# Twelve merge-gate projections as six Strassen pairs, and the recurrence's projection at the end

## The diff under test

Of the 16 gate jobs, four (the first two of each gate) stay as they are. The other twelve become six pairs: the weights of two jobs (256 output channels) by all 1088 tokens are taken as a 2 x 2 block product, with halves of the output channels (128), of the inner dimension (512) and of the tokens (544), in Winograd's form of Strassen's method: seven block products instead of eight. One block product is 2 banks x 4 channel tiles x 3 = 24 matmuls of 272 columns. Four sums of token blocks are formed and split once, four sums of weight blocks are formed for each pair, and five sums join the products. All six pairs, of both gates, run straight behind the recurrence, and all gates go to DRAM. The recurrence's output waits in DRAM too; its output projection moves behind branch B's, to the end, and gates and recurrence output are read back after the heads.

```diff
-N_LRU, N_MIXA, N_GLA = 0, 2 * KT, 4 * KT
+N_LRU, N_GA = 0, 2 * KT
+N_GLA = N_GA + 2
 N_GB = N_GLA + 6 * HEADS
-N_YB = N_GB + 8
-
+N_YB = N_GB + 2
+N_YA = N_YB + KT
+N_END = N_YA + KT
+
+
+HT = NTOK // 2
+HP = HT // 2
+KH = KT // 2
+FORMS = ("A11", "S2", "S1", "S3", "A12", "A22", "S4")
+NF = len(FORMS)
+SUMS = ("S1", "S2", "S3", "S4")
+PLAIN = ("A11", "A12", "A22")
+GATE_PAIRS = [("a", 2), ("a", 4), ("a", 6), ("b", 2), ("b", 4), ("b", 6)]
+NP = len(GATE_PAIRS)
+C_SUM = {name: n + 1 for n, name in enumerate(("U2", "U3", "C22", "C21", "C12"))}
+C_GATE = {name: n + 1 for n, name in enumerate(("P1", "C22", "C11", "C21", "C12"))}
+T1, T3, T2, T4 = range(4)
+REGION = (1, 2, 3, 0)
+T_LO = (T2, T1, T3, T4)
...
+        acc = {"X": (ps[:, 4:6, 0:HP], (4, 5)), "Y": (ps[:, 0:2, 0:HP], (0, 1)), "Z": (ps[:, 2:4, 0:HP], (2, 3))}
+        PRODUCT = (("X", None, 0, True), ("Y", T2, None, True), ("Z", T1, None, True), ("Y", T3, None, False),
+                   ("X", None, 1, False), ("Y", T4, None, False), ("Z", None, 2, False))
...
+            sp.wait_ge(s["lo_ok"], N_GA + 2)
+            load_pair(0)
+            store_hz(KT - 2, "hz_late")
+            store_hz(KT - 1, "hz_late")
+            for i in range(2):
+                sp.wait_ge(s["ga_done"], i + 1)
+                sp.dma_start(gates["a"][i], gtile[:, i, :]).then_inc(s["ga_out"], 16)
+            sp.wait_ge(s["t_lo"], 4)
+            load_pair(1)
+            for p in range(NP):
+                sp.wait_ge(s["fa_lo"], 3 * p + 3)
+                sp.wait_ge(s["w_sum"], 4 * p + 4)
+                if p + 2 < NP:
+                    load_pair(p + 2)
+                elif p % 2 == 0:
+                    for c, col in ((0, COL_Q), (1, COL_K)):
+                        sp.dma_start(raw[:, c], w_in[:, :, col:col + P]).then_inc(s_raw[c], 16)
+                sp.wait_ge(s["c_gate"], 5 * p + C_GATE["C21"])
+                store_pair(p, 1)
+                sp.wait_ge(s["c_gate"], 5 * p + C_GATE["C12"])
+                store_pair(p, 0)
...
+            sp.wait_ge(s["hz_out"], 16 * (KT - 2))
+            sp.wait_ge(s["hz_late"], 32)
+            sp.wait_ge(s["ga_out"], 32)
+            for sm in c_out:
+                sp.wait_ge(sm, 16 * NP)
+            sp.wait_ge(s["job_done"], N_YB)
+            for i in range(2, KT):
+                sp.wait_ge(s["act_lo"], i + 1)
+                sp.dma_start(keep[:, i, 0:NTOK], gates["b"][i][:, 0:NTOK]).then_inc(s["back_in"], 16)
+            for i in range(KT):
+                sp.dma_start(hzs[:, i, 1, :], hz_dram[i]).then_inc(s["back_in"], 16)
+            for j in range(2):
+                sp.dma_start(mal[:, j, 0:NTOK], gates["a"][j][:, 0:NTOK]).then_inc(mal_in[j], 16)
+            with sp.Fori(1, KT // 2) as i:
                 for j in range(2):
-                    load(2 * i + (N_GB + j), (N_GB + j) % 2, w_in[:, :, bass.ds(i * 2 * P + (COL_GB + j * P), P)])
-            sp.wait_ge(s["ma_out"], 16 * KT)
-            with sp.Fori(0, KT // 2) as i:
+                    load(2 * i + (N_YB + j), j, w_go_v[:, :, bass.ds(i * 2 * P + j * P, P)])
...
+            def x_block(slot, k, n):
+
+                ks, cols = slice(k * KH, (k + 1) * KH), slice(n * HT, (n + 1) * HT)
+                pool.tensor_tensor(tsum[:, slot], xn[:, 0, ks, cols].bitcast(F32), xn[:, 1, ks, cols].bitcast(F32), ALU.add).then_inc(s["x_sum"], 1)
+
+            def form_lo(f):
+
+                pool.wait_ge(s["f_hi"], f + 1)
+                pool.tensor_tensor(wlo[form_slot(f)], weights_of(f), whi[form_slot(f)].bitcast(F32), ALU.subtract).then_inc(s["fa_lo"], 1)
+
+            pool.wait_ge(s["hz_out"], 16 * (KT - 2))
+            x_block(T3, 0, 1)
+            x_block(T1, 0, 0)
+            x_block(T2, 1, 1)
+            form_lo(0)
+            pool.wait_ge(s["hz_late"], 32)
+            x_block(T4, 1, 0)
+            for f in range(1, NF * NP):
+                if FORMS[f % NF] in PLAIN:
+                    form_lo(f)
+            with pool.Fori(N_GLA // 2, N_END // 2) as i:
...
-            job(0, N_MIXA, bankA, xn)
+            job(0, N_GA, bankA, xn)
             pe.wait_ge(s["i_tanh"], KT + ONE)
-            job(0, N_MIXA + 1, bankB, xn)
-            pe.wait_ge(s["ga_done"], 1)
-            job(0, N_MIXA + 2, bankA, xn)
-            pe.wait_ge(s["ga_done"], 2)
-            with pe.Fori(0, KT - 3) as i:
-                pe.wait_ge(s["ma_ok"], i + ONE)
-                pe.wait_ge(s["lo_ok"], 2 * i + (N_MIXA + 4))
-                for k in range(KT):
-                    pe.wait_ge(s["act_lo"], k + 1)
-                    piece(N_MIXA + 3, bankB, act_s, 0, range(k, k + 1))
-                piece(N_MIXA + 3, bankB, act_s, 1)
-                piece(N_MIXA + 3, bankB, act_s, 2).then_inc(s["job_done"], 1)
-                pe.wait_ge(s["ga_done"], i + 3)
-                job(i, N_MIXA + 4, bankA, xn)
-            pe.wait_ge(s["ma_ok"], KT - 3 + ONE)
-            job(0, N_MIXA + 2 * KT - 3, bankB, act_s)
-            pe.wait_ge(s["ga_done"], KT)
-            job(0, N_MIXA + 2 * KT - 2, bankA, act_s)
-            pe.wait_ge(s["ma_ok"], KT - 2 + ONE)
-            job(0, N_MIXA + 2 * KT - 1, bankB, act_s)
+            job(0, N_GA + 1, bankB, xn)
...
+            def product(f):
+
+                p, o = divmod(f, NF)
+                banks, form, base, first = PRODUCT[o]
+                name = FORMS[o]
+                if name in PLAIN:
+                    pe.wait_ge(s["fa_lo"], 3 * p + PLAIN.index(name) + 1)
+                else:
+                    pe.wait_ge(s["fs_lo"], 4 * p + ("S2", "S1", "S3", "S4").index(name) + 1)
+                if p == 0 and form is not None:
+                    pe.wait_ge(s["t_lo"], T_LO.index(form) + 1)
+                if o == 0:
+                    if p == 0:
+                        pe.wait_ge(s["ga_done"], 2)
+                    else:
+                        pe.wait_ge(s["c_gate"], 5 * (p - 1) + C_GATE["C11"])
+                elif o == 1:
+                    if p == 0:
+                        pe.wait_ge(s["alo_ok"], PIECES)
+                    else:
+                        pe.wait_ge(s["c_sum"], 5 * (p - 1) + C_SUM["C21"])
+                elif o == 2:
+                    if p > 0:
+                        pe.wait_ge(s["c_sum"], 5 * (p - 1) + C_SUM["C12"])
+                elif o == 3:
+                    pe.wait_ge(s["c_sum"], 5 * p + C_SUM["U2"])
+                elif o == 4:
+                    pe.wait_ge(s["c_gate"], 5 * p + C_GATE["P1"])
+                elif o == 5:
+                    pe.wait_ge(s["c_sum"], 5 * p + C_SUM["U3"])
+                else:
+                    pe.wait_ge(s["c_sum"], 5 * p + C_SUM["C22"])
+                for j, b in enumerate(acc[banks][1]):
+                    for k in range(KH):
+                        wh, wl = whi[form_slot(f)][:, k, :], wlo[form_slot(f)][:, k, :]
+                        if form is not None:
+                            cols = slice(j * HP, (j + 1) * HP)
+                            mh, ml = tf[:, REGION[form], 0, k, cols], tf[:, REGION[form], 1, k, cols]
+                        else:
+                            row, half_n = ((0, 0), (1, 0), (1, 1))[base]
+                            cols = slice(half_n * HT + j * HP, half_n * HT + (j + 1) * HP)
+                            mh, ml = xn[:, 0, row * KH + k, cols], xn[:, 1, row * KH + k, cols]
+                        dst = ps[:, b, 0:HP]
+                        pe.matmul(dst, wh, mh, start=first and k == 0, stop=False, skip_group_check=True)
+                        pe.matmul(dst, wh, ml, start=False, stop=False, skip_group_check=True)
+                        ins = pe.matmul(dst, wl, mh, start=False, stop=(k == KH - 1), skip_group_check=True)
+                ins.then_inc(s["prod"], 1)
+
+            for f in range(NF * NP):
+                product(f)
+            pe.wait_ge(s["c_sum"], 5 * (NP - 1) + C_SUM["C21"])
...
             pe.wait_ge(s["zg_silu"], 2 * HEADS + ONE)
             job(0, N_GB + 1, bankB, xn)
-            with pe.Fori(1, KT // 2) as i:
+
+            pe.wait_ge(s["act_lo"], KT)
+            for j in range(2):
+                pe.wait_ge(gb_tanh[j], 1 + ONE)
+            with pe.Fori(0, KT // 2) as i:
                 for j, b in ((0, bankA), (1, bankB)):
-                    pe.wait_ge(gb_tanh[j], i + ONE)
-                    job(i, N_GB + j, b, xn)
+                    pe.wait_ge(bank_ok[j], i + ONE)
+                    job(i, N_YB + j, b, act_s)
 
             pe.wait_ge(s["act_lo"], 2 * KT)
             with pe.Fori(0, KT // 2) as i:
                 for j, b in ((0, bankA), (1, bankB)):
-                    pe.wait_ge(gb_tanh[j], KT // 2 + ONE)
-                    pe.wait_ge(merged[j], i + ONE)
-                    job(i, N_YB + j, b, act_s)
+                    pe.wait_ge(bank_ok[j], i + (KT // 2 + ONE))
+                    job(i, N_YA + j, b, act_h)
...
+            gate_a(0, bankA)
+            t_hi(1, T1)
+            gate_a(1, bankB)
+            form_hi(0)
+            t_hi(2, T3)
```

(234 more changed lines are left out.)

311 lines of the change are left out of this document (164 added, 147 removed).

## The computation

```python
xn = rms_norm(x, norm_g)
x_lru, z_lru, q, k, v, z_gla, a_lo, gate_logits = jnp.split(xn @ w_in, IN_SPLITS, axis=-1)
h, h_last = rg_lru(causal_conv(x_lru, ...), ...)              # branch A: the recurrence
y_a = (h * silu(z_lru)) @ w_lru_o
y_b = (rms_norm_per_head(gla(q, k, v, g)) * silu(z_gla)) @ w_gla_o
g_a, g_b = jnp.split(sigmoid(gate_logits + b_merge), 2, axis=-1)
out = rms_norm(x + (g_a * y_a + g_b * y_b) @ w_out, final_norm_g)
```

## Where the time went without the edit

| what | value |
|---|---|
| time, median of 3 runs | 1129.38 us (1129.31 to 1130.05) |
| span of the profiled execution | 1127.3 us |
| TensorE busy | 1116.1 us, 99% |
| VectorE busy | 555.4 us, 49% |
| ScalarE busy | 435.5 us, 39% |
| GpSimd busy | 211.0 us, 19% |
| mean granted TensorE clock | 0.999 |
| moved by DMA | 76.25 MB, 68 GB/s over the span |

### Profiler output for the unedited kernel

The page is one execution under the profiler, slowest core; times in us unless marked ns, Lnnn a source line. Parts: engine busy times, 40 slices in busy tenths (PEclk is TensorE's granted clock), DMA queues, the critical chain, the costliest instruction groups (busy, mean ns, idle before and its releaser), DMA issues.

```text
span 1127.3 us, 17606 instructions
## 1 busy us (share of the span) xinstructions
PE 1116.1 (99%) x6857; PEld 1085.4 (96%) x6857; DVE 555.4 (49%) x751; ACT 435.5 (39%) x591; POOL 211.0 (19%) x130
## 2 busy tenths in 40 slices
PE   8999999999999999999999999999999999999997
PEld 8999999999999999999999999999999999999886
DVE  6677777895000001565585476448546003343433
ACT  6345555565111111544644554465454111112311
POOL 5531111122121120110112011111201211120000
PEclk9999999999999999999999999999999999999999
DMA  7221111111222122210221031022102104432332
GB/s 221 69 61 42 42 42 42 42 38 41 73 71 82 57 80 63 76 40 20 79 76 37 23 112 39 19 79 75 37 23 76 37 19 135 151 114 85 103 112 74
DMA packets 95638, 76.25 MB, mean 68 GB/s; under 512 B 3944, under 2 KB 88808, under 8 KB 95608
## 3 DMA queue, kind: packets, MB, share of 16 engines
q1 hardware_dynamic: 85500, 62.32, 18.5%
q10 hardware_dynamic: 10108, 13.53, 3.4%
HBM read 62.04 MB, written 13.80 MB: 67 GB/s over the span
## 4 chain that ended last, share of the span: by engine, by line
issue 64%; PE 26%; POOL 8%; DVE 1%; DMA 1%; POOLq 0%; ACT 0%; SPq 0%; DVEq 0%; ACTq 0%
PE ps L503 8%; PE ps L504 8%; PE ps L505 8%; POOL wlo L460 7%; DMA ngb<-in_norm_g 1%; PE ps L530 0%; POOL lmask L471 0%; POOL lmask L469 0%; DVE xt L1364 0%; PE ps L901 0%; PE ps L900 0%; DVE xn L1354 0%; POOLq L495 0%; ACT whi L934 0%; POOL notfirst L489 0%
## 5 line engine op out<-in xcount | busy, mean ns | idle before, releaser
L503 PE MATMUL ps<-xn,whi 128*128 128x364 f32 (+1 forms) x1344 | 449.4, 334 | 1.7 <-DVE xn L1354 1.2
L505 PE MATMUL ps<-xn,wlo 128*128 128x364 f32 (+1 forms) x1344 | 440.6, 328 | 0.0
L504 PE MATMUL ps<-xn,whi 128*128 128x364 f32 (+1 forms) x1344 | 440.3, 328 | 0.0
L460 POOL TENSOR_TENSOR wlo<-raw,whi 128x1024 fp32r<-128x1024 f32 x72 | 186.6, 2591 | 786.6 <-ACT whi L934 786.5
L503 PEld LDWEIGHTS ps<-xn,whi 128*128 128x128 f32 x1344 | 252.8, 188 | 4.4 <-issue 1.4
L504 PEld LDWEIGHTS ps<-xn,whi 128*128 128x128 f32 x1344 | 253.0, 188 | 0.2
L505 PEld LDWEIGHTS ps<-xn,wlo 128*128 128x128 f32 x1344 | 252.5, 188 | 0.0
L934 ACT ACTIVATE whi<-raw 128x1024 fp32r<-128x1024 f32 x70 | 73.6, 1052 | 149.1 <-PE ps L505 85.1
L504 PE MATMUL ps<-act_s,whi 128*128 128x364 f32 (+1 forms) x384 | 125.9, 328 | 0.0
L503 PE MATMUL ps<-act_s,whi 128*128 128x364 f32 (+1 forms) x384 | 125.7, 327 | 0.0
L505 PE MATMUL ps<-act_s,wlo 128*128 128x364 f32 (+1 forms) x384 | 125.6, 327 | 0.0
(11 more groups left out here) (270 smaller groups left out, 1357.4 us busy)
## 6 DMA issues: line engine op xcount, KB each, us to landing
raw<-in_w_in SPq DMA_DIRECT2D x56, 512.0 KB, 3.8
branch_a<-keep ACTq DMA_DIRECT2D x8, 546.0 KB, 2.8
mal<-branch_a SPq DMA_DIRECT2D x8, 544.0 KB, 4.5
xt<-in_x_prompt SPq DMA_DIRECT2D x8, 512.0 KB, 7.5
raw<-in_w_lru_o SPq DMA_DIRECT2D x8, 512.0 KB, 3.7
st<-in_state_gla ACTq DMA_DIRECT2D x4, 1024.0 KB, 5.4
out<-st ACTq DMA_DIRECT2D x4, 1024.0 KB, 4.4
raw<-in_w_gla_o SPq DMA_DIRECT2D x8, 512.0 KB, 5.6
```

The lines of the kernel that those rows point to most:

```text
L460: pool.tensor_tensor(wlo[:, c % 2], raw[:, c % 2], whi[:, c % 2].bitcast(F32), ALU.subtract).then_inc(s["lo_ok"], 1)
L503: pe.matmul(dst, wh, mh, start=first, stop=False)
L504: pe.matmul(dst, wh, ml, start=False, stop=False)
L505: return pe.matmul(dst, wl, mh, start=False, stop=last)
```

## Timing with the edit

New time over old: 1.0251, so slower.

| what | before | after |
|---|---|---|
| time, median | 1129.45 us (1129.31 to 1130.05, 4 runs) | 1158.17 us (1157.99 to 1158.47, 4 runs) |
| ratio | | 1.0251, 95% interval 1.0237 to 1.0266 |
| span of the profiled execution | 1127.3 us | 1156.8 us (its own time 1158.47) |
| TensorE busy | 1116.1 us | 1113.7 us |
| VectorE busy | 555.4 us | 656.4 us |

What follows compares the result with a forecast made beforehand. TensorE was taken to bound the kernel where the change acts. Sum: 1129.4 - 13.5 (saving) + 9 (front) + 9 (behind the heads) + 2 (read-back) = 1136, taken as 1135 us for possible overlap; range 1126 to 1145.

Steps and rivals of the forecast that it cites:

- The saving: In the six Strassen pairs: 21.7 us a pair against 23.9 for two projections, at 129 ns per 272-column matmul; 13.5 us saved.
- The term in front of the first pair: Before and inside the first pair: input sums and the forming of split operands delay TensorE, 9 us together.
- VectorE is free only after 261.4 us: At the recurrence's end: VectorE then starts differences and low parts, 2.6 us for each.
- over 5 us each: Four input sums on GpSimd, starting near 245 us after its last ordinary split: over 5 us for each sum.
- the chain sum, difference, high part, low part: Before the second product: for the first three forms it ends near 279 us, where TensorE could start at 274.
- The forecast's waits for the second and the fourth product: First pair: second product possible at 274 us, forms ready near 279; fourth form's difference delays product four another 4 us.
- the wait for the low parts of the gated output: Behind the heads: one gate projection ends near 859 us, low parts at 868.0, so TensorE waits 9 us.
- The read-back from DRAM: Behind the heads: 9 MB of gates and branch input precede the third projection's weights on one queue; about 2 us more.
- The rival in the prediction: Whole kernel: 272-column pace holds, both waits half as long, low parts done by 864 us; 1126 us; faster given 0.22.

## Looking back

### Why the prediction missed

The main cause of the outcome: six Strassen pairs save 15.6 us of TensorE's work, and the change brings 45.1 us of new costs around them. They are new waits of TensorE, 31.8 us, a slower pace of the last product, 2.7 us, and the low clock behind each wait, which is the rest, 10.6 us (11 by the paces behind the five waits). The largest single part is in front of the first pair, 24 us, and 12 of these went when GpSimd's sums were taken away. The prediction said slower, and it was slower, but it gave 1135 us with a range to 1145, and the time is 1158.17.

- **The saving was right in kind, a little small.** It was forecast as 13.5 us from a pace of 129 ns for 272 columns, a straight line through 364 and 512 (the forecast's rounded terms, 23.9 and 21.7 us a pair, give 13.2). The pace is 127 ns. With two of the six pairs turned back, the stretch in front of the heads showed 21.35 us for a pair against 23.9 for two plain projections, 2.55 us a pair.

- **The term in front of the first pair failed: 9 us forecast, 24 measured.** The step that failed is "VectorE is free only after 261.4 us". It took the recurrence's end from the trace before, and GpSimd's sums of "over 5 us each" as running beside it. They do not run beside it, though the price of the sums was about right: alone, one took 4.88 us. While GpSimd added the input blocks, from 245.4 to 263.2 us, a scan of 2.4 us took 7.05 and a copy of 8 columns 4.80, whole instructions of the two engines taking turns; the recurrence ended at 273.6 us, and TensorE, with nothing to do meanwhile, stood for 10.1 us. The trace before could have warned: an instruction of VectorE on 8 columns took 2.26 us there while GpSimd's split ran, and takes 0.17 with GpSimd idle. With the sums taken off GpSimd (ScalarE copying the high parts alone) the kernel took 1144.98 us, 13.2 less (12.0 by the front of the two traces). With the same sums started behind the recurrence the scan was back at 2.43 us, but the kernel took 1159.56 us, as the first product then waited 10.3 us for GpSimd. That run excludes the other suspect, the new stores to DRAM, which it kept.

- **The rest of that term, the chain sum, difference, high part, low part, was the size forecast, in part by luck.** The forecast's waits for the second and the fourth product were 5 and 4 us. With GpSimd freed they measured 4.1 and 3.5. But TensorE was ready for the second product at 276.0 us, not at 274, and what held it to 280.2 was also ScalarE, which copied tail rows and issued transfers ahead of the last high part, and the evacuation of the low-rank product behind the low part; the forecast had neither. What was not counted besides is the clock: behind each wait the granted clock fell to its lower level, and matmuls of 272 columns ran at 227 ns instead of 127. Behind the 5.3 us wait, the 24 matmuls of the second product lost 2.5 us so.

- **Behind the heads, the wait for the low parts of the gated output was right, 9 us forecast and 8.9 measured.** The forecast took the low parts' end from the trace before, where the same collisions with GpSimd's splits lengthen it; they make up to 3.3 us of the wait. With four gate projections put back there it vanished, but for 1.7 us of evacuation and 1.0 us of GpSimd's weights. Again the low clock behind it was missed: six triplets of 364-column matmuls took 5.6 us instead of 3.0.

- **The read-back from DRAM, named as "most of the risk", cost nothing.** No wait of TensorE in the profile ends on the 9 MB or on the weights behind them. The 2 us forecast for it stood in the place of a wait that was overlooked: 5.1 us at the start of the moved projection, whose last low part VectorE forms only behind the last evacuation of the projection before, and then in 3.37 us instead of 1.28, as GpSimd's split runs. With the low part put ahead of the evacuation, and nothing else changed in that stage but an address, the wait was gone.

- **The last product's slower pace was not foreseen.** The weights' tile moved to another place in memory, and the matmuls that read it as the moving operand went from 227 to 233 ns. Set 64 bytes later, they went at 227 ns again: 2.7 us.

The rival in the prediction had both waits half as long, and 1126 us. Neither was. With GpSimd's sums replaced by ScalarE's copies (which leaves out the low part of the input), the low part of the moved projection ahead of the evacuation, the weights' tile 64 bytes later and two pairs given up, all at once, the kernel took 1131.96 us, 2.7 over the kernel before: four pairs save 10 us, the front still loses 12, and the part behind the heads 2.7 in the waits of 1.7 and 1.0 us.

### What to carry to other kernels

When work moves to an idle engine, ask what it shares with the engine whose chain ends last: here three sums of 4.9 us on GpSimd made VectorE's recurrence end 12 us later, and TensorE waited for it. The sign to look for is a tiny instruction that takes as long as the other engine's: 2.26 us for 8 columns. In a kernel whose bottleneck engine is 99% busy, price a saving of its work against every wait that the new order opens, and add the low clock behind each wait, 1.6 to 2.6 us for every one of 2.4 to 10 us here. Work that covers the splits of the next stage is worth its place: with six gate projections fewer behind the heads TensorE waited there for 8.9 us, and putting four back saved 8.7.

### What the runs showed of the hardware

VectorE and GpSimd excluded one another by whole instructions, both ways, in scans, sums and products of two tensors: the second of GpSimd's sums took 7.02 us, the first 4.88, as VectorE's scan was under way when it was issued. Even a copy of 8 columns took 4.80 us, against 0.17 with GpSimd idle; a copy of one column just ahead of it took 0.14.

The pace of matmuls of the fp32r type fits, at the higher clock, columns / 2.4 GHz plus some 13.5 ns at 272, 364 and 512 columns (125 to 127, 165 to 167, 227 ns), so cutting a matmul short costs little; by this fit, an estimate, the 24 more matmuls of each pair are 0.3 us.

A start address of the moving operand 64 bytes off made a 512-column matmul 6.6 ns slower (233 against 227 ns, over the 416 matmuls of the last product). The stationary operand stayed where it was. Which multiple the address has to have was not tried.
